# Output gate tiles of an mLSTM branch as two seven-product pairs, with weight sums on GpSimd

**Profile.** One profiled execution on the slowest core, in us unless ns is written; L12 is line 12 of the kernel. 1 busy time (PEld: TensorE's weight loads), 2 busy tenths in 40 slices (PEclk: granted clock), 3 DMA queues, 4 the chain that ended last, 5 costly groups with the idle time before them and its releaser, 6 DMA issues.

```text
span 1448.2 us, 29289 instructions
## 1 busy us (share of the span) xinstructions
PE 1429.0 (99%) x12858; PEld 1339.5 (92%) x12858; DVE 1048.1 (72%) x1790; ACT 299.3 (21%) x586; POOL 71.9 (5%) x141
## 2 busy tenths in 40 slices
PE   7999999999999999999999999999999999999998
PEld 4899999888988899999999999988898889999998
DVE  5699889788534659997988886787963546756656
ACT  2111101542223031110031110035222311211101
POOL 7010000000000000000000000000000000000000
PEclk9999999999999999999999999999999999999999
DMA  9899786443422567987667886463342247566440
GB/s 348 287 316 328 286 306 187 124 131 102 117 61 76 187 205 247 317 307 261 254 224 246 277 277 232 147 165 131 117 117 61 60 146 244 164 204 204 176 145 30
DMA packets 214047, 283.04 MB, mean 195 GB/s; under 512 B 13288, under 2 KB 177504, under 8 KB 213920
## 3 DMA queue, kind: packets, MB, share of 16 engines
q1 hardware_dynamic: 194976, 211.11, 44.8%
q0 software_dynamic: 17952, 69.21, 13.1%
q10 hardware_dynamic: 992, 0.85, 0.2%
HBM read 280.10 MB, written 1.05 MB: 194 GB/s over the span
## 4 chain that ended last, share of the span: by engine, by line
PE 98%; DVE 1%; issue 0%; ACT 0%; POOL 0%; ACTq 0%; POOLq 0%; DVEq 0%
PE ps L1787 97%; PE ps L1791 1%; DVE arena L1646 0%; DVE hT L1772 0%; ACT xn L676 0%; ACT hT L676 0%; DVE arena L1641 0%; POOL ada_stage L606 0%; DVE x L1187 0%; POOL spread L602 0%; ACT x L676 0%; ACTq L254 0%; POOL eps L597 0%; DVE scale_c L1314 0%; DVE shift_c L1311 0%
## 5 line engine op out<-in xcount | busy, mean ns | idle before, releaser
L1787 PE MATMUL ps<-hT,ring 128*128 128x128 f32 (+2 forms) x2448 | 404.1, 321 | 2.7 <-ACT hT L676 2.7
L1787 PEld LDWEIGHTS ps<-hT,ring 128*128 128x128 f32 (+1 forms) x2448 | 351.5, 192 | 38.5 <-issue 10.2
L1787 PE MATMUL ps<-y_both,arena 128*128 128x128 f32 x2304 | 266.6, 275 | 1.0 <-issue 1.0
L1787 PEld LDWEIGHTS ps<-y_both,arena 128*128 128x128 f32 x2304 | 261.8, 192 | 1.5 <-issue 1.5
L1787 PEld LDWEIGHTS ps<-arena 64*64 64x64 f32 (+1 forms) x3792 | 221.6, 153 | 16.8 <-issue 10.8
L1787 PE MATMUL ps<-arena 64*64 64x64 f32 (+3 forms) x3792 | 235.3, 243 | 1.3
L1787 PE MATMUL ps<-arena,ring 128*128 128x128 f32 (+1 forms) x1312 | 186.5, 294 | 0.0
L1787 PEld LDWEIGHTS ps<-arena,ring 128*128 128x128 f32 x1312 | 171.3, 192 | 6.6
L1014 DVE SCALAR_TENSOR_TENSOR ada_acc<-ada_stage,cond,ada_acc 128x1024 f32<-128x1024 f32 (+1 forms) x119 | 148.9, 1252 | 5.1 <-DMA ada_stage<-in_ada_w_dram 1.4
L1787 PE MATMUL ps<-y_both,ring 128*128 128x128 f32 (+1 forms) x1024 | 150.8, 301 | 0.0
L1787 PEld LDWEIGHTS ps<-y_both,ring 128*128 128x128 f32 x1024 | 138.6, 192 | 6.4
(11 more groups left out here) (304 smaller groups left out, 1379.4 us busy)
## 6 DMA issues: line engine op xcount, KB each, us to landing
ring<-in_ffn_w_in_dram SPq DMA_DIRECT2D x86, 1024.0 KB, 7.7
ada_stage<-in_ada_w_dram POOLq DMA_DIRECT2D x66, 1024.0 KB, 5.7
ring<-in_ffn_w_out_dram SPq DMA_DIRECT2D x44, 1024.0 KB, 6.6
ring<-in_mix_w_in_dram SPq DMA_DIRECT2D x46, 512.0 KB, 5.1
ring<-in_mix_w_in_dram SPq DMA_DIRECT2D x12, 1024.0 KB, 5.4
ring<-in_mix_w_in_dram SPq DMA_DIRECT2D x6, 1536.0 KB, 6.2
ring<-in_mix_w_out_dram SPq DMA_DIRECT2D x8, 1024.0 KB, 5.2
arena<-in_ada_w_dram SPq DMA_DIRECT2D x6, 1024.0 KB, 13.7
```

The costliest lines, as they stand in the source:

```text
L1787: return nc.tensor.matmul(out_, lhsT, rhs, start=start, stop=stop, **kw)
```

**Old kernel.**

| | before |
|---|---|
| median of 3 runs | 1450.27 us |
| profiled execution, own time | 1449.96 us |
| its span | 1448.2 us |
| TensorE matmul busy | 1429.0 us (99%) |
| TensorE weight load busy | 1339.5 us (92%) |
| VectorE busy | 1048.1 us (72%) |
| ScalarE busy | 299.3 us (21%) |
| GpSimd busy | 71.9 us (5%) |
| granted TensorE clock | 0.995 |

**Reference program.**

```
def mlstm_branch(p, conv_w, conv_b, gate_b, ln_g):
    qk, v, o, gates = jnp.split(pf, [2 * wd, 3 * wd, 4 * wd], axis=-1)   # wd = 512
    qk = jax.nn.silu(causal_depthwise_conv(qk, conv_w, conv_b))
    ...
    h = head_norm(h, MLSTM_NORM_EPS).reshape(bsz, t_len, wd) * ln_g
    return jax.nn.sigmoid(o) * h

def token_mixer(h, w_in, ...):
    p = h @ w_in
    p_r, p_m, p_g = jnp.split(p, [RWKV_COLS, RWKV_COLS + MLSTM_COLS], axis=-1)
    ...
    g_r, g_m = jnp.split(jax.nn.sigmoid(p_g), 2, axis=-1)
    return (g_r * y_r + g_m * y_m) @ w_out
```

**Change tried.** The output gate's four tiles become two pairs, `o 0` and `o 1`. Their weight sums, and those of the second branch gate pair `gates 1`, are made by GpSimd in its own stream, after the adaLN loads of the first half step. VectorE combines the results; ScalarE copies the first block product of each pair and applies one sigmoid to all four tiles later.

```diff
--- before.py
+++ after.py
@@ -117,9 +117,11 @@
 
 PAIRS = (("k 1", 2, 0, (2, 0), (2, 128)), ("q 1", 0, 1, (5, 128), (5, 256)), ("mk 0", 2, 0, (6, 0), (6, 128)),
          ("mk 1", 0, 1, (6, 256), (7, 0)),
+         ("o 0", 0, 0, (8, 256), (9, 0)), ("o 1", 2, 1, (9, 128), (9, 256)),
          ("gates 0", 0, 0, 0, None),
          ("gates 1", 2, 1, 1, None))
 PAIR_NAMES = [pair[0] for pair in PAIRS]
+POOL_SUMS = ("o 0", "o 1", "gates 1")
 
 
 def pair_before(label, buffers):
@@ -656,7 +658,24 @@
                 po.tensor_tensor(mask_n[:, n, :], mask_n[:, n, :], mask_n[:, n - 1, :], ALU.subtract)\
                   .then_inc(*PO.step("constants" if n == 1 else None))
 
+            def pair_sums(l, label):
+
+                buffer = PAIRS[PAIR_NAMES.index(label)][2]
+                po.wait_ge(*PE.at(l, pair_before(label, True)))
+                for use in pair_uses(label):
+                    po.wait_ge(*landed(l, use))
+                a, b = pair_weights(l, label)
+                a11, a12, a21, a22 = a[:, 0:4, :], a[:, 4:8, :], b[:, 0:4, :], b[:, 4:8, :]
+                s1, s2, s3, s4 = (in_sums[:, buffer, n] for n in range(4))
+                po.tensor_tensor(s1, a21, a22, ALU.add).then_inc(*PO.step(f"s1 {label}"))
+                po.tensor_tensor(s3, a11, a21, ALU.subtract).then_inc(*PO.step())
+                po.wait_ge(*PO.at(l, f"s1 {label}"))
+                po.tensor_tensor(s2, s1, a11, ALU.subtract).then_inc(*PO.step())
+                po.wait_ge(*PO.last(l))
+                po.tensor_tensor(s4, a12, s2, ALU.subtract).then_inc(*PO.step(f"sums {label}"))
+
             for l in range(DEPTH):
+                PO.layer = l
                 for half in range(2):
                     for n, (layer, col) in enumerate(ada_blocks(l, half)):
                         for h in range(UNITS):
@@ -667,6 +686,9 @@
                             if half and n == 0:
                                 po.wait_ge(*DV.at(l, "merge 3"))
                             po.dma_start(wide_stage(v), unit_rows(layer, col, h)).then_inc(ada_full[v % 2], 16)
+                    if half == 0:
+                        for label in POOL_SUMS:
+                            pair_sums(l, label)
             PO.close()
 
 
@@ -895,21 +917,21 @@
                 act(e_t[:, :, :], e_t[:, :, :], ACT.Exp, "e")
                 ac.wait_ge(*DV.at(l, "convolved"))
                 act(qk[:, :, :], qk[:, :, :], ACT.Silu, "qk ready")
-                ac.wait_ge(*PE.at(l, "o 0"))
-                act(sig_o[:, 0:2, :], duo(0), ACT.Sigmoid, "o 0")
+                first_of("o 0")
                 ac.wait_ge(*PE.at(l, "k turned"))
                 for h in range(NH):
                     act(wk[:, h, :], quad(6)[:, h, :], ACT.Copy, "wk" if h == 3 else None,
                         scale=cols_m[:, 16 + h:17 + h])
+                first_of("o 1")
                 for b in range(2):
                     ac.wait_ge(*PE.at(l, f"state {b}"))
                     act(c_aug[:, 2 * b:2 * b + 2, :], duo(4 + b)[:, :, 0:129], ACT.Copy, f"state {b}")
-                ac.wait_ge(*PE.at(l, "o 1"))
-                act(sig_o[:, 2:4, :], duo(1), ACT.Sigmoid, "o 1")
                 first_of("gates 0")
                 ac.wait_ge(*DV.at(l, "m variance"))
                 act(stat[:, 1, 0:8], stat[:, 1, 0:8], ACT.Sqrt, "m deviation", scale=1.0 / P, bias=eps[:, 2:3])
                 first_of("gates 1")
+                ac.wait_ge(*DV.at(l, "o 1"))
+                act(sig_o[:, :, :], sig_o[:, :, :], ACT.Sigmoid, "o 1")
                 for ct in range(2):
                     ac.wait_ge(*DV.at(l, f"gates {ct}"))
                     act(branch_gates[:, ct], branch_gates[:, ct], ACT.Sigmoid, f"gates {ct}")
@@ -1570,6 +1592,7 @@
                     dv.wait_ge(*PE.at(l, f"mv {t}"))
                     free(V.tensor_copy(v_aug[:, t, :, 0:128], quad(2 + t)), f"mv {t}")
 
+                pair("o 0", lambda i: sig_o[:, i, :])
                 dv.wait_ge(*AC.at(l, "e"))
                 scale = float(P) ** -0.5
                 for c in range(2):
@@ -1580,7 +1603,7 @@
                 free(V.scalar_tensor_tensor(q_in[:, :, :], quad(7), scale, qk[:, 0:4, P:T], ALU.mult, ALU.mult),
                      "q_in")
                 pair_sums("gates 0")
-                pair_sums("gates 1")
+                pair("o 1", lambda i: sig_o[:, 2 + i, :])
 
                 dv.wait_ge(*PE.at(l, "num"))
                 num = ps[:, 4:8, :].rearrange("p a (b c) -> p (a b) c", b=2)
@@ -2077,7 +2100,7 @@
                         one(1, halves(a, 4), x21)
                         pe.wait_ge(*DV.at(l, "in t sums"))
                         one(3, halves(b, 4), t4)
-                        pe.wait_ge(*DV.at(l, f"sums {label}"))
+                        pe.wait_ge(*(PO if label in POOL_SUMS else DV).at(l, f"sums {label}"))
                         one(2, s3, t3).then_inc(*PE.step(f"{label} bank"))
                     if not end:
                         return
@@ -2209,11 +2232,8 @@
                     last = mm(ps[:, 5, 4 * n:4 * n + 4], R[:, row, c * P:c * P + P], ident[0:4, 0:4])
                 last.then_inc(*PE.step("m columns"))
                 values(1, 0, 1)
-                pe.wait_ge(*DV.at(l, "mk 1"))
-                tile(0, 0, w, 256)
+                pair("o 0")
                 owed[0] = True
-                w = block_of(9)
-                tile(0, 1, w, 0, label="o 0")
 
                 pe.wait_ge(*AC.at(l, "qk ready"))
                 pe.wait_ge(*DV.at(l, "e args"))
@@ -2228,7 +2248,8 @@
                 for h in range(NH):
                     last = mm(quad(7)[:, h, :], head_rows(h), R[:, wi, P:T])
                 last.then_inc(*PE.step("inter spread"))
-                tile(1, 0, w, 128)
+                pe.wait_ge(*DV.at(l, "mv 1"))
+                pair("o 1", end=False)
                 pe.wait_ge(*AC.at(l, "wk"))
                 pe.wait_ge(*DV.at(l, "mv 0"))
                 for h in range(NH):
@@ -2237,7 +2258,7 @@
                     last = mm(duo(4 + h // 2)[:, h % 2, 0:129], wk[:, h, :], v_aug[:, 0, h, :])
                     if h % 2:
                         last.then_inc(*PE.step(f"state {h // 2}"))
-                tile(1, 1, w, 256, label="o 1")
+                pair("o 1", begin=False)
                 owed[0] = True
                 pe.wait_ge(*DV.at(l, "q_in"))
                 pe.wait_ge(*DV.at(l, "mv 1"))
@@ -2249,8 +2270,6 @@
                     if c:
                         last = mm(dst, q_in[:, h, :], c_aug[:, h, :], start=False)
                 last.then_inc(*PE.step("num"))
-                pe.wait_ge(*AC.at(l, "o 0"))
-                pe.wait_ge(*AC.at(l, "o 1"))
                 for ct in range(2):
                     pair(f"gates {ct}")
                     owed[0] = True
```

**Predicted.** The prediction took TensorE to bound the kernel where the change acts. It added 4.6 us of waiting and took off 2.6 us saved by pairs, 2.0 us above 1450.3: 1452.2 us, range 1446.9 to 1458.0.

**Effect.** New time over old: 1.0101, so slower.

The changed kernel takes 1463.78 us (median of five, 1461.52 to 1468.77), against 1450.27 us before (1448.68 to 1450.86, five runs of the same comparison). The ratio is 1.0101, with a 95% interval of 1.0085 to 1.0116: slower by 13.5 us, where 1452.2 us was forecast and 1458.0 us was the upper end of the range.

A forecast was written before the change was run, and what follows sets the result against it.

The forecast's parts named there:

- A pair saves 0.65 us, four pairs 2.6 us: TensorE in the mixer: 6.25 us per pair against 6.9 us for two full output gate tiles; 2.6 us over two layers.
- VectorE's unpacking costs nothing: VectorE unpacks two pairs per layer in its idle time, at no cost.
- The collision is on the taps, and it ends in the Silu before the scores; slack 1.2 us: GpSimd's output gate sums meet VectorE's convolution taps; the Silu releases the scores; slack 1.86 us, 1.2 us with TensorE earlier.
- VectorE loses 0.5 us at each of seven meetings, 3.5 us late, 2.3 us of waiting: VectorE before the last tap: estimated delay from GpSimd's sums, giving 2.3 us of waiting per layer, 4.6 us in all.
- The forecast's own way to clearly slower: Each GpSimd sum holds VectorE 0.8 us, 6.4 us per layer: 5.2 us of waiting per layer, about 1458 us.
- The sums themselves should be in time: GpSimd's output gate sums: 13 us remain for the first four, and a VectorE sum takes 684 ns.
- The chance of 0.20 for "faster by over 0.2%": Whole kernel: chance 0.20 of being faster by over 0.2%, beside 0.42 for within 0.2% and 0.38 for slower.
- the best case of the sum: Whole kernel if VectorE loses nothing to GpSimd's sums: 1447.7 us, hardly 0.2% faster.

**Why the prediction was wrong.**

The measured time is 1463.8 us, against 1452.2 forecast with a range of 1446.9 to 1458.0. The main cause of the loss: GpSimd's eight output gate sums of 128x512 per layer collide with VectorE's convolution, above all with its taps, which read two SBUF tensors; the last tap ends 6.8 us late, TensorE waits 5.2 us per layer for the Silu that follows them, and comes out of the wait at half its clock. With GpSimd's sums added to the kernel before and nothing else changed, but for two waits on them that held nobody up, the kernel took 1462.15 us against 1449.6; with the change in place and those sums cut to one column it took 1445.95 us.

- **"A pair saves 0.65 us, four pairs 2.6 us."** Right. With the sums cut to one column the first output gate pair took 6.25 us, exactly as the branch gate pair before, and the kernel was faster by 3.5 us (ratio 0.9976, 0.9964 to 0.9988).
- **"VectorE's unpacking costs nothing."** Right: that same run contains it and has no wait.
- **"The collision is on the taps, and it ends in the Silu before the scores; slack 1.2 us."** Right, place and chain. This is where the trace shows the wait, ended by ScalarE in both layers. The slack was about 1.4 us with the sums cut to one column. The taps were not all of it: two `tensor_scalar` of the same convolution lost 1.7 of the 7.0 us.
- **"VectorE loses 0.5 us at each of seven meetings, 3.5 us late, 2.3 us of waiting."** This step failed in its size. Six taps took about 1.37 us instead of 0.485, and two `tensor_scalar` 1.24 us instead of 0.41: 0.8 to 0.9 us lost at each of eight meetings, one for each sum, 7.0 us in all, and 5.2 us of waiting per layer instead of 2.3. That is 5.8 us of the 11.6 us by which the forecast was too low. The 0.5 us came from how long a small GpSimd copy of 64 columns was held up by VectorE, which is the wrong direction and the wrong size. The loss of VectorE goes by the GpSimd sum that it meets: 0.87 us on average for one of 512 columns, which takes 1.30 to 1.45 us, and nothing at the taps for one of a single column. The forecast's own way to clearly slower, 0.8 us per sum and 5.2 us of waiting, had the wait right.
- **What the sum left out: the clock.** 10.4 us of waiting less the pairs' gain gives 1457 to 1458 us, not 1463.8. Before the wait the granted clock was 1.00, and behind it 0.50 over seven microseconds and 0.59 over the next seven: the scores, the transposes and about half of the second output gate pair ran at 1.2 GHz instead of 2.4. With TensorE kept busy through the same wait by 12 extra matmuls per layer the clock stayed at 1.00, and the kernel took 1457.99 us (ratio 1.0056, 1.0034 to 1.0077), 6.5 us less by the ratios than the changed kernel (1.0101). No row of before could price it, as TensorE is never idle in that mixer, but the rows of the first 60 us show a clock below 1.00 (0.86 over 25 to 60 us) near the stretches where it waits.
- **"The sums themselves should be in time."** Right: the first four were done at 338.8 us, 7.5 us before the first product that needs them (346.4), though each took about twice the 0.684 us of the VectorE sum that they were judged by.
- **The chance of 0.20 for "faster by over 0.2%".** No term stood behind it: the best case of the sum, in which VectorE loses nothing, was 1447.7 us, 0.18% below the time before.

The sum as measured, per layer: about 1.5 us gained by two pairs (half of 2.6 to 3.5), 5.2 us of waiting, about 3.3 us for the clock, together near 7 us, or 14 us for the two layers, where 13.5 us was measured. The scatter of the changed kernel's own runs, 7 us, is larger than that of before, 2.2 us. How long the lower clock lasts fits it: about 13 us in each layer of the changed kernel's slowest run, 3 us in the profiled run with the sums alone. With the sums made by VectorE it was long in the first layer of one execution and short in the second; what decides that isn't shown here.

That reads are what collides was tested by memsets: GpSimd wrote the same buffer for 8.9 us beside the same taps, these kept their 1.52 us per three, and the kernel took 1446.72 us. The Trainium skill, SBUF — State Buffer, "Who interferes with whom", says that a VectorE instruction with two SBUF inputs contends with a GpSimd instruction that reads SBUF, not with one that only writes it; the traces agree, with 1.37 us for a tap of 0.485 us beside sums and 0.485 us beside memsets. Its section "Summary: rules for kernel authors" says that the second of the two to issue is fully blocked until the first finishes. For VectorE the traces fit that, with 0.87 us lost to a sum of about 1.3 us; the sums themselves went only from 1.27 us to between 1.30 and 1.45 us. "Who interferes with whom" also says that a copy or `tensor_scalar` in its 2-port mode contends. The `tensor_scalar` did slow, from 0.41 to 0.67 us beside memsets and to 1.24 us beside sums, while no row shows in which mode it ran.

Not tried: to move the sums to a stretch where VectorE is idle or reads PSUM. The trace says where one would look: VectorE waits from 349.7 to 353.6 us in the kernel before, but the sums of the first pair are needed near 348.

**What to carry to other kernels.**

An engine with nothing to do isn't free to use: before work goes to GpSimd, look at what VectorE reads in the same microseconds. Here the sums cost VectorE 7.0 us when GpSimd made them and 5.3 us when it made them itself. If VectorE's chain has less slack than the collision, price the loss by the other engine's instruction, here about 0.87 us for each sum of 1.3 us. Where a TensorE that never idles gets a wait like the one here, add the work behind it at half clock: here about 3.3 us on top of a wait of 5.2 us.

**What the hardware showed that was not expected.**

- One idle wait of 5.2 us (3.6 us with VectorE's own sums) brought the granted clock from 1.00 to 0.50, and it stayed there for some 3 to 13 us; extra matmuls whose result nobody reads kept it at 1.00 and made the kernel faster by about 6.5 us.
- How long the lower clock lasted did not follow the length of the wait: after 3.6 us of waiting (the sums made by VectorE) the scores and what follows up to the first branch gate pair took 19.3 us in the first layer and 15.1 us in the second, and after 4.5 us (GpSimd's sums alone, full tiles) 15.7 us in both. With the full clock they take about 13.4 us with pairs and 14.1 us with full tiles.
- Beside VectorE's convolution, GpSimd's sums took 1.30 to 1.45 us in the first layer and alone 1.27 us, while VectorE's taps went from 0.485 to 1.37 us: the collision was paid almost wholly by VectorE.
